# Squares of the last two blocks of every norm: added by TensorE in the sum products instead of by VectorE

### Which function is being tuned?

```python
def rmsnorm(x, g):
    xf = x.astype(jnp.float32)
    y = xf * lax.rsqrt(jnp.mean(xf * xf, axis=-1, keepdims=True) + EPS)
    return (y * g.astype(jnp.float32)).astype(x.dtype)
...
memn = rmsnorm(mem, mem_norm_gain)      # 256 tokens
h = rmsnorm(x, norm_gain[l])            # before each attention layer
...
return rmsnorm(x, final_norm_gain)      # then the norms of the second part
```

### What was edited?

For norms with one sum the squares of blocks 6 and 7 are no longer added by VectorE, for norms with two sums those of block 7 (two slots, one for each sum). TensorE takes the slots as they lie: for each tile of 128 tokens it runs the product of PY with the ones, and then one more product for each slot, accumulated in the same column of PSUM. A slot is free again when the sum products are done, where it was free after VectorE's add; and the products wait for the last squares of ScalarE beside the last add.

```diff
@@ square(nm, c, need)
                 i = at["ys"] % 3
                 at["ys"] += 1
+                assert ys_after[i] != "in use"
                 put("square", nm, c, j, need, i, ys_after[i], nm.acc[j])
+                if c >= (6 if nm.second is None else 7):
+                    nm.straight.append((j, i, s_sq.add()))
+                    ys_after[i] = "in use"
+                    continue
                 held.append((nm, j, i, s_sq.add(), nm.acc[j]))
                 nm.acc[j] = ys_after[i] = (s_acc, s_acc.add())
@@ close(nm)
             nm.sums, nm.before_stat = s_sums.add(), s_bcast.n
+            for _, i, _ in nm.straight:
+                ys_after[i] = (s_sums, nm.sums)
@@ TensorE, "sums"
                     for j in range(2 if both else 1):
                         w.wait_ge(*nm.acc[j])
+                    w.wait_ge(s_sq, nm.straight[-1][2])
                     w.wait_ge(s_init, 2)
                     w.wait_ge(*until[B_X])
                     for j in range(2 if both else 1):
+                        slots = [i for jj, i, _ in nm.straight if jj == j]
                         for t in range(nm.n // 128):
                             a = 1024 * j + nm.base + 128 * t
-                            m = e.matmul(PS[:, B_X, 4 * j + t:4 * j + t + 1], PY[:, a:a + 128], ON[:, :], start=True, stop=True)
+                            out = PS[:, B_X, 4 * j + t:4 * j + t + 1]
+                            e.matmul(out, PY[:, a:a + 128], ON[:, :], start=True, stop=False)
+                            for i in slots:
+                                m = e.matmul(out, YS[:, i, 128 * t:128 * t + 128], ON[:, :], start=False, stop=i == slots[-1])
                     m.then_inc(s_sums.sem, 1)
```

More of the change, by code:

```diff
@@ L84, in __init__ @@
         self.before = []
+        self.straight = []
 class Chunk:
```

### What did one profiled run look like?

How to read it: one execution, slowest core, us unless ns; L and a number is a source line. 1 busy time by engine, 2 the same in 40 slices (tenths; PEclk the granted TensorE clock), 3 DMA queues, 4 the chain that set the end, 5 groups by cost and what they waited for, 6 DMA issues and landing times. The chain is left out here.

```text
span 2378.2 us, 35378 instructions
## 1 busy us (share of the span) xinstructions
PE 2284.0 (96%) x11782; PEld 1939.8 (82%) x11782; DVE 1611.1 (68%) x3297; ACT 1312.1 (55%) x3022; POOL 686.5 (29%) x843
## 2 busy tenths in 40 slices
PE   7999999999999999999999999898998999999999
PEld 6888788888887878888888888786777888887887
DVE  7444676677886433346655566668789788889787
ACT  6444566566775434456656556655555645455532
POOL 3454332311245542222222222555562300000000
PEclk9999999999999999999999999999999999999999
DMA  7322101111243342323232233532352633345734
GB/s 225 117 72 67 40 24 32 32 34 47 61 125 108 94 132 64 93 67 94 85 93 87 77 93 94 188 89 75 88 170 71 201 105 111 113 141 177 229 110 139
DMA packets 331203, 241.68 MB, mean 102 GB/s; under 512 B 66320, under 2 KB 284688, under 8 KB 330512
## 3 DMA queue, kind: packets, MB, share of 16 engines
q1 hardware_dynamic: 331024, 239.42, 33.1%
HBM read 195.59 MB, written 43.78 MB: 101 GB/s over the span
## 5 line engine op out<-in xcount | busy, mean ns | idle before, releaser
L2853 POOL TENSOR_TENSOR WS<-WR,WS 128x256 fp32r<-128x256 f32 x635 | 494.4, 798 | 1027.0 <-ACT WS L2187 1025.0
L1937 PE MATMUL PS<-HT,WS 128*128 128x512 f32 x1492 | 605.6, 406 | 23.5 <-POOL WS L2853 6.5
L1939 PE MATMUL PS<-HT,WS 128*128 128x512 f32 x1492 | 585.9, 393 | 0.0
L1938 PE MATMUL PS<-HT,WS 128*128 128x512 f32 x1492 | 584.6, 392 | 0.0
L1937 PEld LDWEIGHTS PS<-HT,WS 128*128 128x128 f32 x1492 | 282.9, 190 | 83.9 <-issue 15.1
L1939 PEld LDWEIGHTS PS<-HT,WS 128*128 128x128 f32 x1492 | 282.1, 189 | 62.1
L1938 PEld LDWEIGHTS PS<-HT,WS 128*128 128x128 f32 x1492 | 283.5, 190 | 52.2
L2187 ACT ACTIVATE PT<-PS 128x512 fp32r<-128x512 f32 x352 | 185.7, 528 | 208.5 <-PE PS L2050 208.2
L2187 ACT ACTIVATE WS<-WR 128x256 fp32r<-128x256 f32 x658 | 245.7, 410 | 89.2 <-PE PS L1939 61.8
L2435 DVE TENSOR_TENSOR PT<-PS,PT 128x512 fp32r<-128x512 f32 x352 | 211.4, 609 | 94.0 <-ACT PT L2187 91.6
L2083 PE MATMUL PS<-PT,QKV 128*128 128x256 f32 (+1 forms) x1248 | 209.3, 289 | 3.2 <-DVE YB L2614 2.4
(11 more groups left out here) (286 smaller groups left out, 4594.8 us busy)
## 6 DMA issues: line engine op xcount, KB each, us to landing
WR<-in_w_in_odd SPq DMA_DIRECT2D x106, 256.0 KB, 2.9
EO<-in_grid SPq DMA_DIRECT2D x48, 384.0 KB, 3.1
WR<-in_ffn_in SPq DMA_DIRECT2D x60, 256.0 KB, 2.9
WR<-in_w_in_even SPq DMA_DIRECT2D x100, 128.0 KB, 2.6
WR<-in_w_out_odd SPq DMA_DIRECT2D x48, 256.0 KB, 2.8
yd<-PY SPq DMA_DIRECT2D x44, 256.0 KB, 3.3
EO<-in_ffn_in SPq DMA_DIRECT2D x35, 256.0 KB, 3.1
WR<-in_w_in_even SPq DMA_DIRECT2D x34, 256.0 KB, 2.9
```

What stands on the lines that cost most here:

```text
L1937: e.matmul(out, wh, rh, start=start, stop=False)
L1938: e.matmul(out, wh, rl, start=False, stop=False)
L1939: return e.matmul(out, wl, rh, start=False, stop=stop)
L2853: e.tensor_tensor(ws(i, 1, n), RAW[raw_slot(u)][:, o:o + n], f32(ws(i, 0, n)), ALU.subtract).then_inc(s_wlop.sem, 1)
```

### How fast was the old version?

| | |
|---|---|
| median of three runs | 2373.8 us (2369.51 to 2375.25) |
| the profiled execution: its time, its span | 2380.02 us, 2378.2 us |
| TensorE matmul busy | 2284.0 us (96% of the span) |
| TensorE weight loads busy | 1939.8 us (82%) |
| VectorE busy | 1611.1 us (68%) |
| ScalarE busy | 1312.1 us (55%) |
| GpSimd busy | 686.5 us (29%) |
| granted TensorE clock, mean | 0.989 of full speed |

### What was expected?

The prediction took TensorE as the bound, busy for 96% of the span. Plus 15, minus 1 at the memory norm, minus 1 at other waits, minus 2 to 3 absorbed gave about plus 11 us: 2385 us, range 2377 to 2391.

### Did it help?

Run time went up by 0.83%.

The changed kernel takes 2393.43 us (median of five, 2391.03 to 2394.61) against 2373.8 us before (also five, 2369.51 to 2375.25): 1.0083 times as long, 95% interval 1.0071 to 1.0096, 19.6 us slower. The profiled execution of after took 2393.43 us with a span of 2391.6 us. That of before, at 2380.02 us, was some 6 us above its own median, so the two traces differ by only 13.4 us.

A forecast was written before the change was run, and what follows sets the result against it.

The forecast's parts named there:

- What bounds the kernel: Whole kernel: TensorE is the bound, matmuls busy for 96% of the span, no gap around the sums of one norm.
- The price of a product: At the norms' sums: each added product costs TensorE 0.20 to 0.25 us, 14 to 17 us for 68, nearly all on the path.
- What is given back: At TensorE's waits for VectorE: savings at the memory norm, at the other waits and by absorption, set against plus 15 us.
- minus 1 at the memory norm: At the kernel's start: two adds fewer let TensorE start about 1.0 us sooner; four more products cost as much again.
- minus 1 at the other waits: At TensorE's other waits for VectorE's adds: two adds fewer give back at most 1.4 us each; 1 us was taken.
- minus 2 to 3 absorbed: Elsewhere: a later TensorE finds some waits for the less busy VectorE shorter, estimated at 2 to 4 us.
- The strongest way to the other side: Pooling blocks and last feed-forward norms: if VectorE sets the pace, its saved 12 us hide the products, about 2370 us.

### Why the time rose by 19.6 us where 11 were forecast

The main cause is the 68 added sum products of TensorE: with these products alone, all of VectorE's adds kept, the kernel took 2396.71 us against 2375.89, 20.8 us more; with the adds gone and no products it took 2369.91, 6.0 us less. They cost in two ways, TensorE's time and a lower clock, and the forecast had only the first.

*What bounds the kernel: right.* The forecast took TensorE's list as the bound around the norms (96% busy, no gap around the sums). The added products showed up in the time nearly in full: the products alone cost 11 to 14 us besides the clock, of 15 us by their price.

*The price of a product: right.* Forecast were 0.20 to 0.25 us each, 14 to 17 us for 68. At the full clock the sums of one 512-token norm grew from 0.81 us to 2.60, that is 1.79 us for eight products, 0.22 each; 68 at that price are 15.2 us. Only the four of the first norm, of the memory, cost more, 0.43 each.

*What is given back: right in size, as far as it can be told apart.* The forecast took 4 to 5 us off the 15, for two adds fewer at each norm, and so came to plus 11. Without the clock's part the changed kernel took 7 to 10 us more than the 15 runs of before, and up to 3 us more than that against the runs that it was timed beside, which were 2 to 3 us faster. The range comes from how the clock is priced, at all of (1 - clock) x span or at 0.7 of it. With the adds gone and no products this part was 3 to 4 us under before, close to the 4 to 5 forecast. At the memory norm the forecast took 1 us off for an earlier start and had some 1 us for its four products in the 15. TensorE did start 0.92 us sooner (8.04 us instead of 8.96), but the four products took 1.7 us, as TensorE ran at half speed there, and the sums reached VectorE 0.8 us later (10.77 instead of 9.98). At the other norm where TensorE had waited for the adds, for 2.18 us, it stood idle for 1.49 after the change, 0.7 less, where minus 1 was forecast.

*The step that failed: the sum had no term for TensorE's clock.* It ended with "plus 15, minus 1 at the memory norm, minus 1 at the other waits, minus 2 to 3 absorbed". The missing term is plus 7 to 10 us, about what the forecast was short of (19.6 us measured, 11 forecast). In the trace of before the granted clock falls within 8 us from the start of the sums in one of the eight 512-token norms, after the change in six of eight. Ahead of these falls TensorE issued one-column products without a gap, for 2.1 to 2.6 us, and from the fall on it ran at half, the 1.2 GHz level instead of 2.4: the next 512-column products started 0.43 us apart instead of 0.23. In one such place, up to 792.3 us, some eight products started 0.20 us later each, 1.6 us in all. Over all runs the mean clock was 0.9862 after, in five runs, and 0.9904 in 15 runs of before. As (1 - clock) x span that is 33.0 us against 22.8, 10.2 us more. Among runs of one kernel, 44 runs in all, 1 us more by this count goes with about 0.7 us of time, so some 7 us of it may be what reaches the time. The two profiled executions alone would not show it: the clock also falls at other places, at more cost in the trace of before (25.6 us against 17.1), and between these two the clock's difference is only some 3 us.

That it is the narrow products that bring the clock down is shown from two sides, each with 68 added products as well. Where they moved 128 columns instead of one, the interruption at the norm that was compared was just as long (2.60 us) but no fall came behind any of the eight sums in the one execution profiled, the mean clock of six runs was 0.9917 where the one-column products had 0.9865, and the kernel took 2387.31 us, 9.4 us less than with one column. Where half of them stood some 3 us further on, ahead of the broadcast, two of eight had a fall, the clock was 0.9895 and the time 2389.81 us, 6.9 us less. The page "TensorE: Matmul & The Clock Gate" of the Trainium skill, in Part 1 on the clock gate, has the same two levels and says that activity releases the throttle. The trace agrees on the levels, with the 0.43 and 0.23 us above. Here the clock fell with products being issued: ahead of four of the six falls TensorE had no idle time in the 7 us before, and ahead of one it had stood idle for 1.49 us.

*The strongest way to the other side* was that VectorE's saved 12 us would shorten TensorE's waits and hide the products, for 2370 us. VectorE did become 12.9 us less busy. But with the adds gone and no products the kernel gained only 6.0 us, of which 2 to 3 may be the clock's, within the scatter of its ten runs; 15 us of products can't hide in that.

*Left open.* How much of the loss is the clock's and how much the products' own time is known only to some 3 us, as above; and the products alone and the missing adds together make 14.8 us where the change made 17.5 against the same runs of before. Which of the norms has a fall behind it changes between kernels, and each kernel was profiled once. Stretches of 3.49 us in a norm with two sums had no fall behind them after the change, and some of 2.60 us had one, so what decides at a single norm is open. Nor was it tried whether fewer added products, those of one block, stay clear of the falls.

### What carries over to other kernels?

An fp32 product of one moving column is not cheap for TensorE: it cost 0.22 us here, and twelve products took the same 2.60 us whether eight of them moved one column or 128, so up to 128 it is not the columns that cost. Four such products, which take 512 tokens, replace one add of 512 columns, 0.69 us on VectorE. On a kernel whose TensorE is the bound, moving such sums from a VectorE with slack to TensorE is a loss by that count alone, 0.88 us of the bound for 0.69 us of slack. When a change puts longer runs of narrow products between wide ones, look at the granted clock behind them, not only at their own length, and compare the listed clocks of several runs, since falls elsewhere hide the difference in a single pair of traces. In these runs, splitting the run in two or widening the products gave back 7 to 9 us of 21.

### What did the runs show of the hardware that was not expected?

The granted clock falls while TensorE issues products without a gap: with 24 records of one-column fp32 products together in 2.60 us (32 in 3.49 us in the norms with two sums), six of eight norms had a stretch at the 1.2 GHz level that began within the sums or up to 1.4 us behind them. With 128 columns in the added products, in the same 2.60 us, there was none in the execution profiled, and the mean clock over its runs was 0.9917 instead of 0.9865.

PE's busy share does not show it. It was 96% before and after, and in the eight-microsecond stretches behind the sums PE was busy for all 8.00 us at a clock of 0.63 as at 1.00. The page "Perfetto Trace Analysis" of the Trainium skill says, in the note on judging how close a kernel is to roofline, that matmul busy time is a bad metric of how close a kernel is to its limit, as matmuls are pipelined. These rows agree that it is a bad measure; the reason that they show is the clock.

The falls also make the time of one kernel vary from run to run: the six runs of the kernel with 128-column products went from 2379.74 us at a mean clock of 0.994 to 2395.1 us at 0.988. The difference of clock, 0.006 of 2386 us, is 14.3 us, and that of the times 15.4. Among the 15 runs of the kernel before time followed the clock less closely, 0.6 us for each us by this count.
